# A retention and short-convolution step on one core: squares, gate, mean and 1/std of the layer norms moved

**Profiler page.** One profiled execution on the slowest core, in us unless ns is written; L12 is line 12 of the kernel. 1 busy time (PEld: TensorE's weight loads), 2 busy tenths in 40 slices (PEclk: granted clock), 3 DMA queues, 4 the chain that ended last, 5 costly groups with the idle time before them and its releaser, 6 DMA issues.

```text
span 1725.7 us, 30961 instructions
## 1 busy us (share of the span) xinstructions
PE 1692.3 (98%) x11054; PEld 1642.7 (95%) x11054; DVE 1112.5 (64%) x1700; ACT 668.8 (39%) x983; POOL 173.2 (10%) x238
## 2 busy tenths in 40 slices
PE   7999999999999999999999999999999999999995
PEld 7999999999999999999999999989999999999994
DVE  6656656656656755765665675777776666666455
ACT  4533432443343343343343344543333333333333
POOL 1000000100100100100000010330100000000343
PEclk9999999999999999999999999999999999999997
DMA  8547847855864784784775685434654444454442
GB/s 328 182 148 255 276 150 238 299 180 176 289 215 161 277 269 151 261 288 148 256 274 162 215 301 179 141 121 152 233 196 140 157 136 157 140 155 144 149 152 78
DMA packets 101609, 342.04 MB, mean 198 GB/s; under 512 B 13632, under 2 KB 18368, under 8 KB 101520
## 3 DMA queue, kind: packets, MB, share of 16 engines
q1 hardware_dynamic: 81168, 265.49, 46.0%
q0 software_dynamic: 20352, 75.24, 12.9%
HBM read 292.30 MB, written 40.52 MB: 193 GB/s over the span
## 4 chain that ended last, share of the span: by engine, by line
PE 94%; DVE 2%; DMA 1%; ACT 1%; issue 1%; SPq 0%; POOL 0%; ACTq 0%; DVEq 0%; POOLq 0%
PE proj L1272 23%; PE proj L1277 23%; PE proj L1273 23%; PE proj L1418 4%; PE proj L1426 4%; PE proj L1419 4%; PE qs L1382 2%; PE qs L1383 2%; PE side L1263 1%; PE side L1258 1%; PE side L1257 1%; PE side L1256 1%; PE side L1294 1%; DMA s_out<-state_update 1%; ACT w_hi L526 0%
## 5 line engine op out<-in xcount | busy, mean ns | idle before, releaser
L1272 PE MATMUL proj<-x_hi,w_hi 128*128 128x322 f32 (+2 forms) x2528 | 768.3, 314 | 9.3 <-DVE x_lo L796 8.1
L1273 PE MATMUL proj<-x_lo,w_hi 128*128 128x322 f32 (+2 forms) x2528 | 764.5, 313 | 0.0
L526 ACT CAST w_hi<-w_raw 128x1024 fp32r<-128x1024 f32 x416 | 433.8, 1049 | 417.1 <-PE proj L1273 226.0
L786 DVE TENSOR_TENSOR w_lo<-w_raw,w_hi 128x1024 fp32r<-128x1024 f32 x416 | 511.5, 1235 | 93.7 <-ACT w_hi L526 75.8
L1272 PEld LDWEIGHTS proj<-x_hi,w_hi 128*128 128x128 f32 x2528 | 477.8, 189 | 19.8 <-issue 12.4
L1273 PEld LDWEIGHTS proj<-x_lo,w_hi 128*128 128x128 f32 x2528 | 477.0, 189 | 4.2
L1277 PE MATMUL proj<-x_hi,w_lo 128*128 128x322 f32 (+2 forms) x2528 | 431.4, 313 | 0.7 <-DVE w_lo L786 0.7
L1277 PEld LDWEIGHTS proj<-x_hi,w_lo 128*128 128x128 f32 x2528 | 391.8, 189 | 1.2 <-DVE w_lo L786 1.2
L1418 PE MATMUL proj<-qk_or_z,w_hi 128*128 128x322 f32 x480 | 146.3, 315 | 0.2
L1419 PE MATMUL proj<-qk_or_z,w_hi 128*128 128x322 f32 x480 | 143.9, 311 | 0.0
L877 DVE TENSOR_TENSOR s_lo<-te_for_q_or_prompt_state,s_hi 128x512 fp32r<-128x512 f32 x128 | 86.0, 689 | 85.4 <-ACT s_hi L563 85.2
(11 more groups left out here) (189 smaller groups left out, 1449.8 us busy)
## 6 DMA issues: line engine op xcount, KB each, us to landing
w_raw<-w_head SPq DMA_DIRECT2D x256, 512.0 KB, 4.2
w_raw<-w_conv SPq DMA_DIRECT2D x128, 512.0 KB, 3.5
state_update<-s_in POOLq DMA_DIRECT2D x64, 512.0 KB, 7.5
te_for_q_or_prompt_state<-s_in SPq DMA_DIRECT2D x64, 512.0 KB, 5.2
s_out<-state_update POOLq DMA_DIRECT2D x64, 512.0 KB, 5.4
w_raw<-w_cout SPq DMA_DIRECT2D x32, 512.0 KB, 3.6
s_prompt<-te_for_q_or_prompt_state POOLq DMA_DIRECT2D x8, 512.0 KB, 3.6
head_table<-tables POOLq DMA_DIRECT2D x8, 441.0 KB, 4.8
```

The source lines that it names most:

```text
L526: act.copy(w_hi[:, i % SPL, :], w_raw[:, i % RAW, :]).then_inc(w_h.sem, 1)
L786: TT(w_lo[:, i % SPL, :], w_raw[:, i % RAW, :], f(w_hi[:, i % SPL, :]), ALU.subtract).then_inc(w_l.sem, 1)
L1272: mm(bank[:, 0:n], wh[:, k, :], rhs_h(k), start=(first and k == 0), stop=False)
L1273: x = mm(bank[:, 0:n], wh[:, k, :], rhs_l(k), start=False, stop=False)
```

**Starting point.**

- time, median of 3 runs: 1726.28 us (1726.24 to 1726.38)
- the profiled execution's own time: 1727.29 us
- span of the profiled execution: 1725.7 us
- mean granted TensorE clock: 0.995
- TensorE matmul busy: 1692.3 us, 98%
- VectorE busy: 1112.5 us, 64%
- ScalarE busy: 668.8 us, 39%
- GpSimd busy: 173.2 us, 10%

**Task.**

```python
def layer_norm(x, g, b):
    xf = x.astype(jnp.float32)
    mu = jnp.mean(xf, axis=-1, keepdims=True)
    var = jnp.mean(jnp.square(xf - mu), axis=-1, keepdims=True)
    y = (xf - mu) * lax.rsqrt(var + LN_EPS)
    return (y * g.astype(jnp.float32) + b.astype(jnp.float32)).astype(x.dtype)

def conv_layer(h, w_in, conv_w, w_out, state):
    L = h.shape[1]
    b_gate, c_gate, v, z = jnp.split(h @ w_in, 4, axis=-1)
    u = c_gate * v
    up = (pad with two zero rows, or the two state rows) + u
    conv = sum(conv_w[j] * up[:, j:j + L] for j in range(CONV_WIDTH))
    return (jax.nn.silu(z) * b_gate * conv) @ w_out, up[:, -2:]

for i in range(DEPTH):                      # DEPTH = 2: layer 0 retention (8 heads), layer 1 conv
    mp, ms = mixer_i(xp), mixer_i(xs)       # prompt group and sample group, same weights
    xp = layer_norm(alpha * xp + mp, ln_g[i], ln_b[i])
    xs = layer_norm(alpha * xs + ms, ln_g[i], ln_b[i])
```

**Change tried.** In the first convolution block ScalarE takes the squares of the first norm one chunk later than before, and two of its small steps (the second gain and bias copy, the table load) change places between chunks 4 and 5. In the other convolution blocks the SiLU gate stands behind the rounding of chunk 7 instead of ahead of it. In the second norm VectorE, not ScalarE, copies the mean out of its bank for GpSimd, and reads it itself from the bank; the reciprocal is written to a PSUM bank and read from there; GpSimd subtracts the mean from 14 blocks instead of 13, and one of VectorE's two subtractions stands ahead of the variance. The result is stored in eight stores of two blocks instead of five of four and two, and the convolution state is stored earlier by GpSimd.

```diff
--- before.py
+++ after.py
@@ -71,7 +71,7 @@
 
 
 
-FIRST, SUMS, SQS, TURN, LESS = 4, KT - 2, (KT - 3, KT - 2), 3, 13
+FIRST, SUMS, SQS, TURN, LESS = 4, KT - 2, (KT - 3, KT - 2), 3, 14
 
 
 SLOTS = 8
@@ -368,7 +368,7 @@
                 for i in range(4):
                     load_chunk(HEAD_CH + CONV_CH, j, 4, i, w_cout[j, i])
 
-            groups = [(0, 4), (4, 8), (8, 12), (12, 14), (14, 16)]
+            groups = [(a, a + 2) for a in range(0, KT, 2)]
             for a, b in groups:
                 sp.wait_ge(n_o[1].sem, b)
                 sp.dma_start(y_t[:, a:b, :], acc[:, a:b, META:T]).then_inc(y_out.sem, 16)
@@ -490,6 +490,8 @@
             pool.dma_start(csi[:, :, :, :], cs_in).then_inc(cw_in.sem, 16)
             rest_of_states(HEADS, True)
 
+            pool.wait_ge(cs_made.sem, 2 * NE)
+            pool.dma_start(cs_out, cso[:, :, :, :]).then_inc(cs_st.sem, 16)
             norm_zero(1)
             for k in range(6):
                 add_sum(1, k)
@@ -508,8 +510,6 @@
             pool.wait_ge(st_out.sem, 16 * HEADS)
             for b in range(4):
                 pool.wait_ge(sb_out[b].sem, 32 * HEADS)
-            pool.wait_ge(cs_made.sem, 2 * NE)
-            pool.dma_start(cs_out, cso[:, :, :, :]).then_inc(cs_st.sem, 16)
             pool.wait_ge(cs_st.sem, 16)
 
 
@@ -660,8 +660,6 @@
                 act.activation(gate_touch[:, :], gate_touch[:, :], ACT.Sqrt).then_inc(gate_set.sem, 1)
                 for k in range(first, KT):
                     square(1, k % TURN, k + 1)
-                act.wait_ge(n_mean[1].sem, 1)
-                act.copy(cols(ln_m, 1), bank_r[0][:, 2:N]).then_inc(n_m[1].sem, 1)
                 std(1)
 
             def add_bias(k):
@@ -699,16 +697,18 @@
                         gained_hi(7)
                         for k in CENTRE_CONV[0]:
                             square(0, k, k + 1)
-                    for k in CENTRE_CONV.get(i, ()):
-                        square(0, k % SLOTS, k + 1)
+                    if i > 1:
+                        for k in CENTRE_CONV.get(i - 1, ()):
+                            square(0, k % SLOTS, k + 1)
                     if i == 3:
 
                         act.wait_ge(n_mean[0].sem, 1)
                         act.activation(ln_m[:, :], bank_r[0][:, 0:N], ACT.Copy, scale=-1.0).then_inc(n_m[0].sem, 1)
                         gain_bias(0, 0, bank_p[0], N, 2)
                     if i == 4:
+                        gain_bias(0, 1, bank_p[1], N, 3)
+                    if i == 5:
                         act.activation(gate_touch[:, :], gate_touch[:, :], ACT.Sqrt).then_inc(gate_set.sem, 1)
-                        gain_bias(0, 1, bank_p[1], N, 3)
                     if i == 6:
                         std(0)
                         act.activation(gate_touch[:, :], gate_touch[:, :], ACT.Silu).then_inc(gate_set.sem, 1)
@@ -739,7 +739,7 @@
                         block_bias(j)
                     if i == 6:
                         gain_bias(j, 2, bank_p[0], NOUT, 5)
-                        z_gate(j)
+                z_gate(j)
                 round_chunk(HEAD_CH, j, CPE, CPE)
                 round_chunk(HEAD_CH, j, CPE, CPE + 1)
                 gain_bias(j, 3, bank_p[1], NOUT, 7)
@@ -1018,11 +1018,13 @@
 
 
                 v = [cols(ln_v[:, i], n) for i in range(3)]
-                dve.wait_ge(n_m[n].sem, 1)
                 if n == 0:
+                    dve.wait_ge(n_m[0].sem, 1)
                     dve.scalar_tensor_tensor(v[1], bank_q[:, 0:N], float(KT // FIRST), ln_m[:, :], ALU.mult, add).then_inc(n_f[n].sem, 1)
                 else:
-                    TT(v[1], cols(ln_m, n), cols(ln_c, n), ALU.subtract).then_inc(n_f[n].sem, 1)
+                    dve.wait_ge(n_mean[1].sem, 1)
+                    dve.tensor_copy(cols(ln_m, 1), bank_r[0][:, 2:N]).then_inc(n_m[1].sem, 1)
+                    TT(v[1], bank_r[0][:, 2:N], cols(ln_c, 1), ALU.subtract).then_inc(n_f[1].sem, 1)
                 dve.wait_ge(n_f[n].sem, 1)
                 TT(v[0], v[1], v[1], ALU.mult).then_inc(n_f[n].sem, 1)
 
@@ -1034,20 +1036,20 @@
 
             def over_std(n):
                 dve.wait_ge(n_sd[n].sem, 1)
-                dve.reciprocal(cols(ln_r, n), cols(ln_v[:, 1], n)).then_inc(n_f[n].sem, 1)
+                dve.reciprocal(cols(ln_r, 0) if n == 0 else bank_r[2][:, 2:N], cols(ln_v[:, 1], n)).then_inc(n_f[n].sem, 1)
 
             def norm():
 
                 centre_blocks((15,))
                 mean_step(1)
-                variance(1, bank_q)
 
                 def less(ks):
                     for k in ks:
-                        TT(blk(k, 1), blk(k, 1), cols(ln_m, 1), ALU.subtract).then_inc(n_t2[1].sem, 1)
-
-
-                less(range(LESS, LESS + 2))
+                        TT(blk(k, 1), blk(k, 1), bank_r[0][:, 2:N], ALU.subtract).then_inc(n_t2[1].sem, 1)
+
+                less(range(LESS, LESS + 1))
+                variance(1, bank_q)
+                less(range(LESS + 1, LESS + 2))
                 over_std(1)
                 less(range(LESS + 2, KT))
                 dve.wait_ge(n_f[1].sem, 4)
@@ -1056,7 +1058,7 @@
                         dve.wait_ge(n_t[1].sem, k + 1)
                     else:
                         dve.wait_ge(n_t2[1].sem, k - LESS + 1)
-                    dve.scalar_tensor_tensor(blk(k, 1), blk(k, 1), lnt[:, 0, 1, k:k + 1], cols(ln_r, 1), ALU.mult,
+                    dve.scalar_tensor_tensor(blk(k, 1), blk(k, 1), lnt[:, 0, 1, k:k + 1], bank_r[2][:, 2:N], ALU.mult,
                                              ALU.mult).then_inc(n_s[1].sem, 1)
 
             def read_proj(j, q, bank, out, n):
```

**After the run.** The edit hardly moved the run time (-0.48%).

The changed kernel takes 1718.25 us (median; 1717.73 to 1718.51) against 1726.28 us (1726.23 to 1726.59) for the kernel before: 8.0 us less, ratio 0.9952 with a 95% interval of 0.9942 to 0.9963. The spans of the two profiled executions lie 9.5 us apart, because the one of before was itself 1.0 us over its median (1727.29 us) and the one after 0.5 us under (1717.73 us). The forecast was 1720.8 us in a range that began at 1719.3, so the kernel came out faster than the range allowed.

A forecast was written before the change was run, and what follows sets the result against it. TensorE, busy 98% of the span, was taken as the bound, with an end chain of VectorE, ScalarE and the last store. 1726.3 - 2.5 (squares) - 3.2 (second norm) + 0.2 (stores) = 1720.8 us, between 1719.3 and 1723.2.

The forecast's parts named there:

- the two stops of TensorE: First convolution block, 1115 to 1150 us: TensorE waits 2.5 us for rounded weights; both waits should go.
- the end behind the last bias: After the last bias: last store stays two blocks, 0; eight stores instead of five may give back 0.2 us.
- gate behind the last rounding: SiLU gate moved in the other convolution blocks, where TensorE hardly waits: 0.
- The second norm's term: Kernel's end: bank scalings about 0.47 us, GpSimd's 14 subtractions at 0.85 set the pace; 1719.0 instead of 1722.2, -3.2 us.
- The stretch ahead of the scalings: Second norm: reciprocal some 0.3 us earlier, one contended subtraction less behind it; scalings from 1710.2 instead of 1710.7.
- The squares' term: First convolution block: squares one chunk later, table load after chunk 5's rounding, both TensorE waits go; about -2.5 us.
- the feared 0.5 us in each of 15 blocks: Strongest counter-case: gate (0.56 us) before next block's chunk 0 rounding holds TensorE up; +7.5, 1728.3 us; chance of slower 0.03.

**Why the prediction was right in direction and short in size.**

The forecast was 5.5 us less (1720.8 us) with a range down to 1719.3; the kernel takes 1718.25 us, 8.0 less (6.4 to 10.0). That the bank would speed up the scalings and that the two stops of TensorE would go was right. Three steps failed. The largest is the price of the second norm: it made GpSimd's subtractions the pace of the end at 0.85 us each, and too little was taken off ahead of the scalings. The removed stops were priced by their idle time alone, and the end behind the last bias was taken for fixed.

| part | forecast, us | measured, us | from |
|---|---|---|---|
| squares one chunk later | -2.5 | -3.4 | this part alone: 1723.19 against 1726.60 |
| gate behind the last rounding | 0 | 0 | this part alone: 1726.79 against 1726.60 |
| second norm, to the last bias | -3.2 | -4.5 | traces, from VectorE's read of the last projection block: 19.1 us, now 14.6 |
| from the last bias to the end | +0.2 | -0.4 | traces: 3.5 us, now 3.1 |
| sum | -5.5 | -8.3 | the kernel's time: -8.0 |

**The main cause.** The gain has three parts: 4.5 us of faster arithmetic in the second norm, 3.4 us of stops of TensorE that went, and 0.4 us behind the last bias; they add up to 8.3, with 8.0 measured. The largest single piece, 3.5 of the 4.5 us, has one cause. Two engines at the end of the kernel held each other up, and a PSUM bank for 1/std ended it. A scaling on VectorE with both tensors in SBUF took 0.96 us while GpSimd subtracted, and GpSimd's subtraction 1.0; with 1/std in a bank they take 0.46 and 0.74. That edit made alone in the kernel before brought the last bias 3.5 us forward (the kernel took 1724.57 us against 1726.60, as 1.4 us were lost again behind the last bias); undone alone in the changed kernel it brought back both slow forms and 3.4 us (1721.92 us). The reciprocal itself takes as long into the bank (2.16 us) as into SBUF (2.14). Another 1.0 us comes ahead of the first scaling, from the mean read out of its bank, the new order and the 14 blocks of GpSimd together; these three were not run one by one. The Trainium skill, page "SBUF — State Buffer", section "SBUF: two separate sides", says that a VectorE operation with two SBUF inputs and a GpSimd operation that reads SBUF contend for one shared pair of ports, and that whichever starts first has it for its whole instruction. On the first half the traces agree: what ended the slow forms was one operand moved out of SBUF. The second half they do not bear out, counted from start to start: one of each alone takes 0.46 and 0.74 us, 1.20 together, and a pair took 0.96 to 1.0.

**The second norm's term was mis-sized in two places.** The prediction took 0.85 us for each of GpSimd's 14 subtractions, about halfway between the free and the held-up form, and made GpSimd the pace of the end. That was the step that failed: with the bank no scaling holds GpSimd up any more. The 14 subtractions took 10.2 us, 0.73 each, and GpSimd was done at 1710.6 us, some 0.4 us before the scaling of its last block was due. ScalarE's biases set the pace with 0.465 us each: 3.5 us less instead of 2.7. The stretch ahead of the scalings was put at 0.5 us less and gave 1.0. The prediction took 0.3 us off ahead of the reciprocal for one held-up subtraction less; it was 0.8. In the kernel before two subtractions, 1.47 us together, stood between the last step of the variance and the reciprocal, 1.80 us from start to start. Now one of them stands ahead of that step, both read the mean from its bank and take 0.47 us each, and the distance is 1.01 us, the time of ScalarE's square root and its waits. Ahead of it the squaring of the mean took 0.3 us less, and the subtraction placed there cost 0.4 us. The 0.2 us behind the reciprocal came as forecast.

**The squares' term counted idle time alone.** The prediction said that both stops of TensorE in the first convolution block (0.84 and 1.65 us) would go, and that was so. It priced them by their idle time, 2.5 us. The chunk-to-chunk distances fell from 4.69 to 3.59 us and from 5.48 to 3.54, 0.26 to 0.29 us more than each stop's idle time, and the two distances around them by 0.2 and 0.1 us: 3.4 us. A stream runs on before the recorded end of the last matmul, which the idle time leaves out (0.16 us at the first stop), and the first matmul behind a stop is slower (0.10 us). With this part alone in the kernel before, the distances of 3.59 and 3.54 us were the same and the kernel took 1723.19 us against 1726.60, 3.4 less.

**The end behind the last bias was taken for fixed.** The prediction said that the last store is the same two blocks, so its term was 0, and eight stores might give back 0.2 us. From the last bias to the end it became 0.4 us less instead. With the second norm changed and the old stores kept (1723.70 us), the last bias came 4.5 us earlier but the kernel only 2.9 us: its span ended 4.9 us behind the last bias, where it was 3.5 before and is 3.1 in the changed kernel. Of the 1.7 us between the old stores and the new (4.87 and 3.14 us) some 0.4 are the smaller stores: with five stores and an early state store it was 3.57 us, though in time (1718.89 us against 1718.25) that is within the intervals. The other 1.3 are the early store of the 144 KB of convolution state, read from a comparison of two kernels and no run of its own. The traces show 0.8 of them directly. With the late state store GpSimd waits until it has landed and then closes with a drain of 4.23 us, which ended 0.8 us after SyncE was through. The other 0.5 lie in the stores, which share the transfers with it. In the kernel before slower arithmetic hid this: GpSimd's drain was over 2.0 us before SyncE was through.

**The gate cost and gave nothing,** as forecast: alone it took 1726.79 us against 1726.60 (interval: 1.4 us less to 1.9 us more), and the feared 0.5 us in each of 15 blocks did not come. TensorE's only stop in those blocks in the profile of before, 0.7 us, was not seen in any other execution profiled.

**What to carry to other kernels.**

Where VectorE and GpSimd work side by side on SBUF, look for instructions whose longest duration is far above the shortest (1.04 and 0.54 us for the scaling here), and put one tensor operand of the VectorE instruction in a free PSUM bank: here both engines gained. After such a gain look again behind the last instruction, since stores that were hidden by slow arithmetic may now be the end, and so may an engine that waits late for a small store of its own and then has to drain. And price a removed stop of TensorE by the distance from chunk to chunk, not by the idle time in brackets.

**What the hardware showed beside.**

The hold-up works on both sides and is undone on both: VectorE's scaling took 0.96 us from start to start and takes 0.46, GpSimd's subtraction 1.00 and 0.74. A stop of TensorE cost 0.26 to 0.29 us more than its idle time, at a granted clock of 1.00. Stores of 320 KB landed 2.3 us after their issue where eight of them followed each other, and those of 640 KB after 3.2 us in the kernel before; but the two 320 KB stores behind them took 3.1 us there, so size alone does not set it. GpSimd's closing drain took 4.23 us in each of the five kernels traced with the state stored late. In the changed kernel it began early and ended at 1714.8 us, 4.2 us behind GpSimd's last subtraction and 1.1 us before SyncE was through.
